# A one-layer streaming encoder on eight cores: the down projection in two passes over output halves, the output projection's weights through the other ring, and weight stores placed anew

### Which function is being tuned?

```python
xn = rmsnorm(x, g_pre_mix)
z = xn @ w_in                      # (B,T,6144): xa, ga, u, v, gates (two of 1024)
xc, conv_new = causal_conv(xa, conv_prev, conv_w, conv_b)
hseq, h_last = rglru(xc, h0, w_a, b_a, w_x, b_x, lam)
o_a = (hseq * gelu(ga)) @ w_br_a
vn = layernorm(gelu(v), ln_g, ln_b)
o_b = (gelu(u) * spatial_gate(vn, w_s, b_s)) @ w_br_b
g_a, g_b = split(sigmoid(gates), 2)
mix = (g_a * o_a + g_b * o_b) @ w_out          # the output projection
x = x + rmsnorm(mix, g_post_mix)
hn = rmsnorm(x, g_pre_ffn)
gate, up = split(hn @ w_ffn_in, 2)             # 1024 -> 2 x 2816
f = (silu(gate) * up) @ w_ffn_out              # the down projection, 2816 -> 1024
x = x + rmsnorm(f, g_post_ffn)
```

### What was edited?

Six things are done.

- `s_fout` now passes over output halves: pass p takes units 11p to 11p + 10 of a newly cut `w_ffn_out` (one unit holds 2 of the 22 row blocks, 512 of the 1024 columns), for all 4 sub-tiles, so 4 banks a pass as before, and every unit is loaded once for a tile. Per unit and sub-tile there are 2 matmuls into one bank; the last 4 units go sub-tile by sub-tile.
- `s_final` therefore has half a row after pass 0: its square goes to `stats`, the half times the gain to `sgt` (sub-tiles 0, 1) or `tokf` (2, 3). After pass 1 the second half is multiplied in place in PSUM, and the add into `xres` is done in two halves. All four y stores of a tile come after pass 1. The sample's two banks are one for each pass, and its final norm comes at the end and uses `tokm`.
- `s_out` takes its 8 units from `fring` for tiles 1 to 7 (from `mring` as before for tile 0).
- `FFN_SPAN` is 0.82 for 0.92.
- `STORE_AT` is changed: U is stored in tile 0 (before: tile 4), gate A and branch A in their second use (before: first), the feed-forward's input weights in their third, fourth or fifth (before: second or fourth), the down projection's in their second use (before: first, and it had two uses a tile). By use number u, counted from 0, a pair is loaded in f32 while u is at most `STORE_AT`.
- The sample's layer-norm statistics get a row of `st6` and `mvt` of their own.
- The step costs of the down projection follow its new units (1.73 for 0.87).

```diff
-FFN_SPAN = 0.92
+FFN_SPAN = 0.82
...
 def STORE_AT(q):
     pid = PAIRS[q][0]
+    if W_GTA <= pid < W_GTB:
+        return 1
     if W_GTB <= pid < W_BRA:
         return 3
-    if W_U <= pid < W_V:
-        return 4
-    if W_FG <= pid < W_FG + 11:
+    if W_FG <= pid < W_FO:
+        j = pid - W_FG
+        return 2 if j < 6 else 3 if j < 14 else 4
+    if pid >= W_FO:
         return 1
-    if W_FG + 11 <= pid < W_FO:
-        return 3
     return 0
...
                     if s == 0:
-                        S["wo"] = [mr.get(W_OUT + k) for k in range(NCH)]
+                        S["wo"] = [(fr if i else mr).get(W_OUT + k) for k in range(NCH)]
...
                 def s_fout(p, j):
                     if j == 0:
-                        S["fo"] = [fbank() for _ in range(4)]
-                        if samp and p == 0:
-                            S["fos"] = [fbank() for _ in range(2)]
-                    got = [fr.get(W_FO + jj) for jj in range(j, j + (NLAST if j == NFF - NLAST else 1))]
-                    for ss in range(2) if len(got) > 1 else (None,):
+                        S["fo", p] = [fbank() for _ in range(NSUB)]
+                        if samp:
+                            S["fos", p] = fbank()
+                    got = [fr.get(W_FO + NFH * p + jj) for jj in range(j, j + (NLAST if j == NFH - NLAST else 1))]
+
+                    def unit(PT, b, lhs_of, reads):
                         with P.atomic("pe"):
                             for jj, (_, w, cell) in enumerate(got, j):
-                                for sx in (ss,) if ss is not None else range(2):
-                                    s = 2 * p + sx
-                                    for h in range(2):
-                                        b = S["fo"][2 * sx + h]
-                                        mm(512, ps[:, b, :], ffT[:, jj, s * 128:(s + 1) * 128], w[:, h * 512:(h + 1) * 512], jj == 0, jj == NFF - 1,
-                                           [cell, ("ffT", jj)], [("ps", b)])
...
+                                for u in range(2):
+                                    f = 2 * jj + u
+                                    mm(512, ps[0:PT, b, :], lhs_of(f), w[:, u * 512:(u + 1) * 512], f == 0, f == NFF - 1,
+                                       [cell] + reads(f), [("ps", b)])
+
+                    for s in range(NSUB):
+                        unit(128, S["fo", p][s], lambda f: ffT[:, f, s * 128:(s + 1) * 128], lambda f: [("ffT", f)])
+                    if samp:
+                        unit(64, S["fos", p], lambda f: ffT_s[:, f, :], lambda f: [("ffT_s", f)])
 
                 def s_final(p):
-                    for ss in range(2):
-                        s = 2 * p + ss
+                    for s in range(NSUB):
+                        b = S["fo", p][s]
+                        tk, tc = (sgt[:, s, :], ("sgt", s)) if s < 2 else (tokf[:, (s - 2) * 512:(s - 1) * 512], ("tokf", s - 2))
+                        q = stat()
+                        act(512, junk[:, p * 512:(p + 1) * 512], ps[:, b, :], AF.Square, [("ps", b)], [("st", q)],
+                            chain="junk", accum=stats[:, q:q + 1], scale=1.0 / 32.0)
+                        if p == 0:
+                            S["q0", s] = q
+                            dve(512, lambda e, tk=tk, b=b: e.tensor_tensor(out=tk, in0=ps[:, b, :], in1=gbc_pf[:, 0:512], op=ALU.mult),
+                                [("ps", b), ("gbc_pf",)], [tc])
+                            continue
...
-                        post_norm(S["fo"][2 * ss:2 * ss + 2], 128, xb, xc, gbc_pf, "gbc_pf", EPS, *((tokm, "tokm") if alt else (tokf, "tokf")))
+                        dve(512, lambda e, b=b: e.tensor_tensor(out=ps[:, b, :], in0=ps[:, b, :], in1=gbc_pf[:, 512:1024], op=ALU.mult),
+                            [("ps", b), ("gbc_pf",)], [("ps", b)])
+                        r = rstd_from(stats[:, q0:q0 + 1], 128, stats[:, q:q + 1], EPS, [("st", q0), ("st", q)], op0=ALU.add)
+                        for h, (src, sc) in enumerate(((tk, tc), (ps[:, b, :], ("ps", b)))):
+                            dve(512, lambda e, h=h, src=src, xb=xb, r=r: e.scalar_tensor_tensor(
+                                out=xb[:, h * 512:(h + 1) * 512], in0=src, scalar=stats[:, r:r + 1], in1=xb[:, h * 512:(h + 1) * 512],
+                                op0=ALU.mult, op1=ALU.add), [sc, ("st", r), xc], [xc])
...
-                    for j in range(NFF - NLAST + 1):
-                        add(0.87 * (NLAST if j == NFF - NLAST else 1), lambda p=p, j=j: s_fout(p, j))
+                    for j in range(NFH - NLAST + 1):
+                        add(1.73 * (NLAST if j == NFH - NLAST else 1), lambda p=p, j=j: s_fout(p, j))
...
+    wfo = g("w_ffn_out").reshape(NFH, 2, 128, 2, 512).transpose(3, 0, 2, 1, 4).reshape(NFF, 128, 1024)
```

More of the change, by code:

```diff
@@ L17 @@
 NFF = 22
+NFH = NFF // 2
 SEQ = 2048
@@ L485, in build_program @@
         stats = sb("stats", [128, 96])
-        st6 = sb("st6", [128, 2, 2, 6])
-        mvt = sb("mvt", [128, 2, 2])
+        st6 = sb("st6", [128, 3, 2, 6])
+        mvt = sb("mvt", [128, 3, 2])
         identb = sb("identb", [128, 128], BF16)
@@ L924, in s_v @@
                         unit(lambda k: xnT_s[:, k, :], 64, b, K_xnT_s)
-                        evac(64, b, gv_s[0:64, h * 512:(h + 1) * 512], [("gv_s", h)] + K_gv_s[2 * h:2 * h + 2], 0)
+                        evac(64, b, gv_s[0:64, h * 512:(h + 1) * 512], [("gv_s", h)] + K_gv_s[2 * h:2 * h + 2], 2)
                         if h == 1:
-                            ln(64, 0, gv_s[0:64, :], [("gv_s", 0), ("gv_s", 1)] + K_gv_s, gv_s[0:64, :], K_gv_s)
+                            ln(64, 2, gv_s[0:64, :], [("gv_s", 0), ("gv_s", 1)] + K_gv_s, gv_s[0:64, :], K_gv_s)
                             act(1024, vh_s[0:64, :], gv_s[0:64, :], AF.Copy, K_gv_s, K_vh_s)
@@ L1288, in s_fout @@
-                                if samp and p == 0 and ss != 1:
-                                    for h in range(2):
-                                        b = S["fos"][h]
-                                        mm(512, ps[0:64, b, :], ffT_s[:, jj, :], w[:, h * 512:(h + 1) * 512], jj == 0, jj == NFF - 1,
-                                           [cell, ("ffT_s", jj)], [("ps", b)])
-                def s_final(p):
-                    for ss in range(2):
-                        s = 2 * p + ss
+                                for u in range(2):
+                                    f = 2 * jj + u
+                                    mm(512, ps[0:PT, b, :], lhs_of(f), w[:, u * 512:(u + 1) * 512], f == 0, f == NFF - 1,
+                                       [cell] + reads(f), [("ps", b)])
@@ L1300, in s_final @@
                         owner[xc] = None
-                        alt = i == NT - 1 and s == NSUB - 1
-                        post_norm(S["fo"][2 * ss:2 * ss + 2], 128, xb, xc, gbc_pf, "gbc_pf", EPS, *((tokm, "tokm") if alt else (tokf, "tokf")))
+                        dve(512, lambda e, b=b: e.tensor_tensor(out=ps[:, b, :], in0=ps[:, b, :], in1=gbc_pf[:, 512:1024], op=ALU.mult),
[5 more added lines that the diff above has]
+                                op0=ALU.mult, op1=ALU.add), [sc, ("st", r), xc], [xc])
                         r0 = (i % TPS) * TT + s * 128
@@ L1308, in s_sfinal @@
                     owner["xr", NSUB] = None
-                    post_norm(S["fos"], 64, xres[:, NSUB, :], ("xr", NSUB), gbc_pf, "gbc_pf", EPS, tokf, "tokf")
+                    post_norm([S["fos", 0], S["fos", 1]], 64, xres[:, NSUB, :], ("xr", NSUB), gbc_pf, "gbc_pf", EPS, tokm, "tokm")
                     P.op("sp", lambda e: e.dma_start(out=ys, in_=xres[0:64, NSUB, :]), reads=[("xr", NSUB)], dma_sem=y_sems[NSUB],
@@ L1315, in ffn @@
                 for p in range(2):
-                    for j in range(NFF - NLAST + 1):
-                        add(0.87 * (NLAST if j == NFF - NLAST else 1), lambda p=p, j=j: s_fout(p, j))
+                    for j in range(NFH - NLAST + 1):
+                        add(1.73 * (NLAST if j == NFH - NLAST else 1), lambda p=p, j=j: s_fout(p, j))
                     add(0, lambda p=p: s_final(p))
-                    if samp and p == 0:
-                        add(0, s_sfinal)
+                if samp:
+                    add(0, s_sfinal)
                 return st
@@ L1373, in make_in_maps @@
     vcol = w_in[:, 3072:4096].reshape(4, 2, 128, 2, 512).transpose(3, 0, 2, 1, 4).reshape(8, 128, 1024)
+    wfo = g("w_ffn_out").reshape(NFH, 2, 128, 2, 512).transpose(3, 0, 2, 1, 4).reshape(NFF, 128, 1024)
     order = [w_in[:, 0:1024], w_in[:, 1024:2048], w_in[:, 2048:3072], vcol, w_in[:, 4096:5120], w_in[:, 5120:6144],
              g("w_br_a"), g("w_br_b"), None, wfi[:, 0:DFF], wfi[:, DFF:2 * DFF]]
-    wt = np.concatenate([g("w_out").reshape(8, 128, 1024) if w is None else w if w.ndim == 3 else _cols(w) for w in order] + [g("w_ffn_out").reshape(NFF, 128, 1024)], axis=0)
```

(1 more changed line is left out.)

1 line of the change is left out of this document (added).

### What does the profiler show before the change?

The page is one execution under the profiler, slowest core; times in us unless marked ns, Lnnn a source line. Parts: engine busy times, 40 slices in busy tenths (PEclk is TensorE's granted clock), DMA queues, the critical chain, the costliest instruction groups (busy, mean ns, idle before and its releaser), DMA issues.

```text
span 2170.7 us, 36559 instructions; the slowest of 8 cores (2157.4 to 2170.7 us)
## 1 busy us (share of the span) xinstructions
PE 2062.5 (95%) x10711; PEld 956.7 (44%) x10711; DVE 1125.8 (52%) x1569; ACT 971.6 (45%) x1528; POOL 504.0 (23%) x824
## 2 busy tenths in 40 slices
PE   4679999998999999999999999999999999999998
PEld 2235445434444444444444444444444444444543
DVE  4482776215683267623774167822676247742542
ACT  4571785114771167513863157611774136711311
POOL 3252342212341123211321122201321112201100
PEclk9789999999999999999999999999999999999999
DMA  8889678899898797989889687447854577446547
GB/s 174 206 175 197 175 169 150 163 231 268 243 192 177 219 275 184 180 205 273 247 216 259 194 258 240 145 155 228 272 182 148 172 240 250 154 149 210 191 166 234
DMA packets 197519, 443.03 MB, mean 204 GB/s; under 512 B 23120, under 2 KB 23184, under 8 KB 197328
## 3 DMA queue, kind: packets, MB, share of 16 engines
q1 hardware_dynamic: 174784, 359.62, 52.3%
q0 software_dynamic: 22544, 81.08, 23.6%
HBM read 468.14 MB, written 53.54 MB: 240 GB/s over the span
## 4 chain that ended last, share of the span: by engine, by line
PE 81%; DMA 9%; ACT 3%; issue 3%; DVE 2%; POOL 1%; SPq 0%; ACTq 0%; POOLq 0%; DVEq 0%
PE ps L567 80%; DMA mring<-wsc 3%; DMA fring<-wt 2%; DMA xpre<-xp 2%; DMA fring<-wsc 1%; PE ps L771 1%; ACT junk L573 1%; ACT L573 1%; DMA xres<-xp 1%; POOL stats L662 1%; DVE xres L798 0%; POOL stats L659 0%; ACT EE L573 0%; DVE XC L870 0%; DVE tokm L789 0%
## 5 line engine op out<-in xcount | busy, mean ns | idle before, releaser
L567 PE MATMUL ps<-hnT,fring 128*128 128x512 bf16 (+2 forms) x2880 | 629.0, 374 | 1.8 <-ACT sgt L573 0.9
L567 PE MATMUL ps<-xnT,mring 128*128 128x512 bf16 x2400 | 568.8, 383 | 16.3 <-ACT T L573 5.7
L567 PEld LDWEIGHTS ps<-hnT,fring 128*128 128x128 bf16 x2880 | 278.5, 98 | 330.6 <-issue 4.3
L573 ACT ACTIVATE T<-ps 128x512 f32<-128x512 f32 x259 | 152.2, 597 | 567.5 <-PE ps L567 549.2
L567 PEld LDWEIGHTS ps<-xnT,mring 128*128 128x128 bf16 x2400 | 231.0, 99 | 285.7 <-issue 30.4
L567 PE MATMUL ps<-fring,ffT 128*128 128x512 bf16 (+1 forms) x1416 | 341.8, 380 | 8.7 <-DMA fring<-wt 4.9
L1092 DVE SCALAR_TENSOR_TENSOR T<-T,ps 128x512 f32<-128x512 f32 x130 | 89.1, 687 | 354.6 <-PE ps L567 354.6
L1254 DVE SCALAR_TENSOR_TENSOR sgt<-sgt,ps 128x512 f32<-128x512 f32 (+2 forms) x182 | 122.6, 674 | 246.7 <-ACT sgt L573 243.8
L573 ACT ACT_TABLE_LOAD x167 | 214.3, 1283 | 35.1 <-PE ps L567 26.4
L567 PEld LDWEIGHTS ps<-fring,ffT 128*128 128x128 bf16 (+1 forms) x1416 | 135.6, 98 | 170.6 <-issue 18.9
L573 ACT ACTIVATE sgt<-ps 128x512 f32<-128x512 f32 (+2 forms) x182 | 107.1, 589 | 221.0 <-PE ps L567 201.1
(11 more groups left out here) (135 smaller groups left out, 1997.8 us busy)
## 6 DMA issues: line engine op xcount, KB each, us to landing
fring<-wsc SPq DMA_DIRECT2D x550, 256.0 KB, 4.0
mring<-wsc SPq DMA_DIRECT2D x488, 256.0 KB, 5.8
fring<-wt POOLq DMA_DIRECT2D x95, 512.0 KB, 9.3
mring<-wt POOLq DMA_DIRECT2D x58, 512.0 KB, 8.4
wsc<-fring SPq DMA_DIRECT2D x49, 512.0 KB, 10.5
xres<-xp SPq DMA_DIRECT2D x31, 512.0 KB, 10.1
yp<-xres SPq DMA_DIRECT2D x31, 512.0 KB, 6.5
xpre<-xp SPq DMA_DIRECT2D x29, 512.0 KB, 9.5
```

Source lines behind the costliest of these rows:

```text
L567: P.op("pe", lambda e: e.matmul(out, lhsT=lhsT, rhs=rhs, start=start, stop=stop), reads=reads, writes=writes, cost=max(27.0, n / 2.4 + 2.5))
L573: P.op("act", lambda e: e.activation(out=out, in_=in_, func=func, **kw), reads=reads, writes=writes, cost=165.0 + 0.833 * n + 93.0 * aps + ...
```

### How fast was the old version?

| | before |
|---|---|
| median of 3 runs (lowest to highest), us | 2175.12 (2171.39 to 2175.6) |
| the profiled execution, us | 2172.2 |
| its span, slowest core (all cores), us | 2170.7 (2157.4 to 2170.7) |
| TensorE busy | 2062.5 us, 95%, 10711 matmuls |
| VectorE, ScalarE, GpSimd busy | 52%, 45%, 23% |
| DMA queues, share of 16 engines: SP's and POOL's | 52.3% and 23.6% |
| scratch loads into fring / mring, 256 KB | 550 / 488 |
| f32 pair loads into fring / mring, 512 KB | 95 / 58 |
| pair stores to the scratch | 69 |

### What did the forecast say?

Time was read from TensorE, so only its idle time and the slower matmuls after it counted; -14 -10.2 -3.5 +2 +5.6 +6 = -14.1 us took 2172.2 to 2158, as a median 2161 (range 2147 to 2180).

### Did it help?

The kernel now needs 0.52% less time.

The changed kernel takes **2161.14 us** (median of 5, 2159.43 to 2163.51), 0.9948 of the time before, with a 95% interval of 0.9933 to 0.9962; run again beside the second set of experiments it took 2160.8, 0.9939 (0.9924 to 0.9955). The eleven runs of both lie between 2159.4 and 2163.5. The forecast was 2161, with a range of 2147 to 2180.

The account below looks back on a forecast made before the run.

Parts of the forecast that it names:

- Tile 1, -14: Tile 1's stretch: waits for f32 and V weight loads, and the slow matmuls behind them, go; 14 us less.
- tokm -6.0, late mring -2.9, fring -1.3: Tiles 2 to 7: output projections' waits for PSUM banks and late weight loads in both rings go; 10.2 us less.
- Third transposes, +5.6: Crossings of tiles 1 to 6: the third xnT transpose waits for an ACT copy, 0.94 us each; 5.6 us more.
- Tile 2, +2 for transfers: Tile 2's down projection: transfers need 74 us for 69 of matmuls; 2 us more (0 to 8).
- I am wrong if a crossing waits over 3 us: Sign against the forecast: it is wrong if any crossing makes TensorE wait over 3 us.
- Last crossing, +6: Tile 7's crossing, without a next mixer: idle time and a slow restart cost 6 us more (3 to 8).
- the last transpose comes on time: Last crossing: after 3.5 us idle and hnT's copy of 1.2 us, the last transpose does not wait; 4.7 us in all.
- The third rival: Crossings lose cover and chains fall back: three of six pay 7.2 us, +21.6, 2183 as a median; chance 0.15.
- Tail, -3.5: End of kernel: final norm gains 1 us, the last down projection's fring waits of 2.5 us go; 3.5 us less.
- 27 more issues on POOL: Whole kernel: 27 more f32 pair loads issued on POOL were put at nothing.
- Tile 0 unchanged: Tile 0's stretch keeps its 66.9 us of TensorE idle time, within 2 us either way.
- 6.4 us for the ring: Tile 1: V loads no longer queue behind the output projection's in mring; 4.5 + 1.9 us go.

Follow-up runs that it names:

- store_old: The changed kernel with the former STORE_AT (old places of the weight stores), all else as changed: 2162.1 us, ratio 0.9960 to the kernel before.
- prep_split: The changed kernel with the third and fourth transposes of the next tile's xnT held behind the first output projection: 2163.8 us.
- plan2: The changed kernel with its planner counting no bytes for the down projection's weight stores, which are still made: 2158.2 us.
- two_tok: The changed kernel with a second buffer, tokf beside tokm, for sub-tiles 1 and 3 in every crossing: 2155.4 us, ratio 0.9916 to the kernel before.
- two_tok_last: The changed kernel with the second buffer tokf for sub-tiles 1 and 3 of the last crossing alone: 2160.4 us.
- halves_only: The kernel before with the two passes over output halves alone (old stores, W_OUT in mring, span 0.92 from tile 2 on): 2201.9 us.
- span92: The changed kernel with FFN_SPAN 0.92 for every feed-forward but the first; some projections multiply by wrong weights: 2192.5 us.
- last92: The changed kernel with FFN_SPAN 0.92 only beside the last tile's mixer; projections 1 to 3 multiply by wrong weights: 2168.0 us.
- out_mring: The changed kernel with the output projection's weights (W_OUT) back in mring for every tile: 2202.5 us, ratio 1.010 to the kernel before.

### Why was the prediction right?

The time was met to 0.1 us; the account behind it was not. Term by term:

- *Tile 1, -14: held in sum.* Idle time of the stretch fell by 8.8 us, where the sum had 9.4 (4.9 + 4.5): the waits for loads fell from 9.4 to 2.5 (f32 pairs 0.4, mring 2.1), those for ScalarE's and VectorE's tiles a little. The clock rose to 1.00, and slow matmuls fell by 5.4 us, where the sum had 4.5. The comparison of need and time by stretch was right in its kind: store_old, with 76 us of need by the same prices for 82, waits for no f32 pair either. So the stores moved for nothing here, which the prediction did not say. The price of 3.2 us a pair is less sure than it looks: the stretch of the earlier trace rows also moved 5.45 MB over SyncE's queue, so it did not move almost only f32 pairs.
- *tokm -6.0, late mring -2.9, fring -1.3: held*; none is left from 600 to 2050 us.
- *Third transposes, +5.6: held* as a size (five waits of 0.95 or 0.94 and one of 1.05 for xnT). prep_split shows that it isn't a separate cost.
- *Tile 2, +2 for transfers: wrong step.* No load of the down projection is waited for in that tile. By the Trainium skill's figure (HBM Reference, Specifications) the stretch would just fit, and no wait came. Whether 3.2 us a pair was too dear or the rings' lead hid the rest, no run separates. Instead its crossing pays 5.1 us besides the wait for xnT, for the planner's order (plan2) and the one tokm buffer (two_tok), which are not fully separated, and some 1.7 us of slow matmuls. "I am wrong if a crossing waits over 3 us" came true for this one.
- *Last crossing, +6: undersized.* It cost 8.2 us of idle time and 2.4 of slow matmuls, 10.6, outside the 3 to 8. The step that failed is "the last transpose comes on time", with one chain of 7.9 us as the whole price: the chains of four sub-tiles pass through the same tokm, ScalarE and VectorE 4.7 us apart, so each falls 1.3 us further behind and the second transpose waits too (2.31). tokm alone is 1.1 us of it (two_tok_last); by the trace the rest is ScalarE's queue and the steps of the chain itself, which no run took apart. The third rival named this pace ("about 4, so the chain falls back") and I did not carry it into this term.
- *Tail, -3.5: -2.0.* The fring waits of 2.5 us are gone, and the last store's issue follows the last matmul by 4.4 us for 5.1. But the span ends 4.5 us after that issue, for 3.0. The stores are not the reason, though the sum's bounds rested on them: each of the four lands 2.6 us after its issue, as the last two did before. What ends last is GpSimd's closing DRAIN, an instruction that the other engines wait for at the end of the program; before and after, length in ns:

```profile
L449 POOLq DRAIN  x1: 4439/4439/4439, 2165.6 to 2165.6; - x1
...
L451 POOLq DRAIN  x1: 6807/6807/6807, 2151.8 to 2151.8; - x1
```

  Here the step "27 more issues on POOL", put at nothing, failed by about 1.4 us: the DRAIN takes 4.4 to 4.5 us in the three kernels with 153 f32 pairs (before, store_old, halves_only) and 6.8 to 6.9 in all traces with 180. Why it grows with them is not shown.
- *Tile 0 unchanged: to 3.5 us.* 66.9 became 63.4 on the profiled core, more than the 2 us allowed, and 65.1 became 63.0 as the median of the cores. Core by core it goes from 61.7 to 69.5 before and from 59.5 to 64.2 after, so much of it can be chance.

The two crossings thus cost 7.7 us more than the sum had (3.1 and 4.6), and the tail 1.5; by these terms the span should have fallen by 4.9, not 14.1. It fell by 11.9: tile 0 gave 3.5 of idle time, and some 3.5 I can't assign to a term. By stretch, idle time and slow matmuls together, tile 1 gave 14.2 us (14 foreseen), tiles 2 to 7 cost 10.0 (3.4 foreseen), the end gave 2.9 (3.5) and tile 0 5.2 (0): tile 0 made up for most of what the crossings cost more (12.3 in all for the 11.9, since stops under 0.15 us count twice). The last 2 us lie between profile and median, 2.9 apart before and 0.8 after (2160.35 and 2161.14). The hit of 0.1 us is partly luck; the direction and the size are not, since the median over the cores of the time to the last matmul falls by 13.9 (2157.7 to 2143.8).

**What was not seen at all** is how the parts hang together. The sum gave each its own price: 6.4 us for the ring, 5.6 + 6 - 6 for the span, the rest for halves and stores. Undone one by one from the changed kernel they cost 41.7 (ring), about 31 (span, in a kernel whose projections read overwritten weights) and 1.3 (stores, within the scatter), and the halves alone cost the kernel before 27. The traces show two links. With the halves all y stores of a tile come at the end of its down projection, and the x rows for the crossing's adds are issued behind them: with a span of 0.92 the adds wait for those rows (halves_only, span92, last92), with 0.82 they don't. And with the short span the output matmuls run without a break, so that the next tile's units, not the down projection, have to cover the chains; with W_OUT in mring their weights come too late (out_mring). That the kernel before hid its mring waits behind down-projection matmuls between the projections fits this, but is argued, not shown. The prediction's rival at 0.15 and 2183 named both, lost cover and "three waits for y stores in a row before x loads", without a price for the second; out_mring does the first, halves_only, last92 and in part span92 the second.

### What carries over to other kernels?

Price a change of several parts as one: for each part, ask which wait of the *new* arrangement it covers, not only which wait of the old one it removes. A chain that serves several sub-tiles in a row is priced by its pace (the longest loop through one buffer or engine), not by its latency behind the last one. Stores gathered at the end of a pass can delay the loads issued behind them in the same queue, so look at what waits for those loads. And where a hole stands ahead of a consumer that needs several producers, let it start on fewer of them: a split at 256 instead of 384 columns and a second buffer gave 10 us where four larger edits gave 14.

### What did the runs show of the hardware?

- The same loads, stores and matmuls in another planned order took 3.4 us of waits in tile 2's crossing for 6.1 (plan2), and 2.6 us less in the medians of overlapping runs. Moving two transposes took away five waits of 0.95 us and tile 2's hole, and brought enough others to make the kernel 3.0 us longer (prep_split).
- Behind a hole of some 8 us the first 16 matmuls run at half the rate, 2.4 us. In out_mring the holes add 26 us and the tiles grow by 41, so by estimate a wait of TensorE there costs some 1.6 times its length.
- Four 512 KB stores issued within 5.3 us each landed 2.6 us after their issue, as two issued 2.3 us apart did.
- GpSimd's DRAIN at the end of the program takes 4.4 to 4.5 us with 153 f32 pair loads issued from GpSimd and 6.8 to 6.9 with 180, and it can be what ends the program: the span ends 4.5 us after the last store's issue for 3.0.
